# A three-part reordering in a two-block transformer kernel: attention scores, mixer pairs, release of the weight ring

**Profile.** How to read it: one execution, slowest core, us unless ns; L and a number is a source line. 1 busy time by engine, 2 the same in 40 slices (tenths; PEclk the granted TensorE clock), 3 DMA queues, 4 the chain that set the end, 5 groups by cost and what they waited for, 6 DMA issues and landing times. The chain is left out here.

```text
span 4163.6 us, 50828 instructions
## 1 busy us (share of the span) xinstructions
PE 3721.6 (89%) x21926; PEld 2385.5 (57%) x21926; DVE 1954.7 (47%) x2597; ACT 800.6 (19%) x1086; POOL 145.5 (3%) x168
## 2 busy tenths in 40 slices
PE   7999999899999999989969936799997739999996
PEld 3444478445667776667844413688886724444442
DVE  4334444324677777764446967555554450000001
ACT  2000000212444434440020134101101200000001
POOL 0000000000000000000000001011110000000000
PEclk9999999999999999999989956799998859999998
DMA  3011120200000000002021012411001327878775
GB/s 133 31 51 51 41 81 0 101 36 31 31 31 31 31 31 31 16 21 101 1 116 41 21 31 86 144 40 40 21 21 72 125 97 274 329 287 324 308 307 217
DMA packets 83413, 393.63 MB, mean 95 GB/s; under 512 B 17936, under 2 KB 45840, under 8 KB 64656
## 3 DMA queue, kind: packets, MB, share of 16 engines
q1 hardware_dynamic: 78608, 373.91, 23.3%
q0 software_dynamic: 4608, 16.78, 1.5%
HBM read 344.00 MB, written 46.66 MB: 94 GB/s over the span
## 5 line engine op out<-in xcount | busy, mean ns | idle before, releaser
L1212 PE MATMUL ps<-sb_ht,sb_ring 128*128 128x512 f32 x1024 | 444.5, 592 | 3.4 <-PEq L154 3.1
L2854 PE MATMUL ps<-sb_zt,sb_scr 128*128 128x512 f32 x1024 | 442.3, 592 | 1.1 <-ACT sb_scr L2918 1.1
L516 PE MATMUL ps<-sb_scr 128*128 128x256 f32 (+1 forms) x1248 | 408.5, 483 | 0.0
L2854 PEld LDWEIGHTS ps<-sb_zt,sb_scr 128*128 128x128 f32 x1024 | 194.5, 190 | 245.8 <-issue 244.4
L1212 PEld LDWEIGHTS ps<-sb_ht,sb_ring 128*128 128x128 f32 x1024 | 193.3, 190 | 241.6 <-issue 241.6
L516 PEld LDWEIGHTS ps<-sb_scr 128*128 128x128 f32 x1248 | 237.1, 190 | 161.9 <-issue 143.5
L516 PE MATMUL ps<-sb_ht,sb_scr 128*128 128x512 f32 (+1 forms) x736 | 273.6, 518 | 0.0
L516 PE MATMUL ps<-sb_ht,sb_ring 128*128 128x512 f32 x544 | 250.7, 606 | 16.6 <-PEq L154 16.6
L1315 PEld LDWEIGHTS ps<-sb_ring,sb_ht 128*128 128x128 f32 x2048 | 231.2, 192 | 7.7 <-issue 7.7
L2854 PE MATMUL ps<-sb_ring,sb_scr 128*128 128x512 f32 x512 | 226.9, 596 | 8.3 <-DMA sb_ring<-in_expert_gate 5.7
L2944 DVE TENSOR_SCALAR sb_scr<-ps,sb_par 128x1024 f32<-128x1024 f32 x16 | 20.5, 1284 | 449.1 <-PE ps L2854 449.1
(11 more groups left out here) (437 smaller groups left out, 5650.4 us busy)
## 6 DMA issues: line engine op xcount, KB each, us to landing
sb_ring<-in_expert_gate SPq DMA_DIRECT2D x32, 2048.0 KB, 14.2
sb_zt<-in_expert_up SPq DMA_DIRECT2D x32, 2048.0 KB, 18.2
sb_zt<-in_expert_down SPq DMA_DIRECT2D x32, 2048.0 KB, 7.6
sb_ring<-in_hgrn_heads SPq DMA_DIRECT2D x16, 1536.0 KB, 6.8
sb_ring<-in_pool_in SPq DMA_DIRECT2D x8, 2048.0 KB, 8.1
sb_zt<-rwkv_operands SPq DMA_DIRECT2D x16, 768.0 KB, 4.8
sb_ring<-in_mix_in SPq DMA_DIRECT2D x5, 2048.0 KB, 8.7
sb_scr<-in_x SPq DMA_DIRECT2D x16, 512.0 KB, 7.7
```

The costliest lines, as they stand in the source:

```text
L516: last = nc.tensor.matmul(out, lhsT=lhs[:, k, :], rhs=rhs[:, k, :], start=k == 0 and not add, stop=k == kt - 1, skip_group_check=add)
L1212: last = nc.tensor.matmul(M.ps[:, unit, half * 512:(half + 1) * 512], lhsT=w[:, k, cols], rhs=M.ht[:, k, half * 512:(half + 1) * 512], sta ...
L2854: last = nc.tensor.matmul(M.ps[:, unit, j * 512:(j + 1) * 512], lhsT=lhs[:, k, :], rhs=ww[:, k, :], start=k == 0, stop=k == KD - 1)
```

**Starting point.**

| what | value |
|---|---|
| median of 3 runs | 4167.41 us |
| profiled execution: its own time / span in the trace | 4165.39 / 4163.6 us |
| busy, TensorE / VectorE / ScalarE | 89% / 47% / 19% |
| end of the HGRN output projection and norm with memory keys | about 2087 to 2148 us |
| mixer projections | 2148.5 to 2423.5 us |
| VectorE / TensorE busy of the 50 us from 2350 | 47.3 / 40.8 us |
| `heads_prepare` | 2424.6 to about 2629 us |
| VectorE / TensorE busy of the 50 us from 2500, granted clock | 36.4 / 30.7 us, 0.70 |
| second mixer chunk: issued, median landing of the two mixer chunks issued here | 2139.4 us, 11.3 us |

**Computes.**

```python
def hgrn2_mixer(h, w_in, lb, norm_g, w_out):
    ...
    return (o * jax.nn.silu(gate)) @ w_out

def memory_cross_attention(q, mem_n, w_mk, w_mv):
    ...
    s = jnp.einsum('bqhd,bmhd->bhqm', qh, kh).astype(jnp.float32) * (HEAD_DIM ** -0.5)
    pr = jax.nn.softmax(s, axis=-1).astype(vh.dtype)
    o = jnp.einsum('bhqm,bmhd->bqhd', pr, vh)

def conformer_conv(pc, conv_w, conv_b, ln_g, ln_b):
    val, gate = jnp.split(pc, 2, axis=-1)
    u = val * jax.nn.sigmoid(gate)
    u = lax.conv_general_dilated(u, conv_w[:, None, :], ...)   # 31 taps, depthwise, 384 channels
    ...

def rwkv7_bidirectional(pr, ...):
    pf = token_shift_centred(pr, shift_mu)
    ...
    kk = kk * lax.rsqrt(jnp.sum(kk * kk, axis=-1, keepdims=True) + L2_EPS)
    for d, (wd, ad) in enumerate(((wdf, adf), (wdb, adb))):
        w = jnp.exp(-DECAY_SCALE * jax.nn.sigmoid(decay_w0[d] + jnp.tanh(wd) @ decay_up[d]))
        a = jax.nn.sigmoid(iclr_a0[d] + ad @ iclr_up[d])
        k_d = heads(k * (1.0 + (a - 1.0) * k_a))
        ...
```

**Patch.** First, in the output projections with four chunks, the ring is released at unit 4 of 8, not after the last. Second, the first pairs of the mixer projection are regrouped: each of the first three gives a value tile and its gate, from blocks in two chunks; taps on a tile may begin once its pair is done, 12 for each of pairs 1 to 4 and 9 for each later one, where before they began at pair 3 (13, 9, then 10). Both first chunks are waited for at the start, and the first product of pair 4 is no longer issued one pair ahead. Third, in `heads_prepare`, ScalarE takes the key norms (Ln, Exp) ahead of the second unit's sigmoids, VectorE's first scan no longer waits for the key norms' sums, and TensorE issues the scores of a tile ahead of the second rank product of a unit, or ahead of both.

```diff
--- before.py
+++ after.py
@@ -885,8 +885,13 @@
                 block_product(nc, d, X, B22, True).then_inc(p3_mm, 1)
                 if u + 1 < UNITS:
                     p2(u + 1)
-            pe.wait_ge(p3_mm, UNITS)
-            pe.sem_inc(W.used, chunks)
+                if chunks == 4 and u == TT // 2:
+                    pe.wait_ge(w_sums, 8)
+                    pe.wait_ge(p3_mm, TT // 2)
+                    pe.sem_inc(W.used, chunks)
+            if chunks == 2:
+                pe.wait_ge(p3_mm, UNITS)
+                pe.sem_inc(W.used, chunks)
 
         @block.vector
         def _(dve):
@@ -1656,15 +1661,19 @@
     mu0, mu1 = M.p("mu_prev"), M.p("mu_next")
     own = M.small[:, 32:32 + RT]
     PAIRS, RW0 = 10, 4
-    WHAT = ((("value", 2), ("gate", 0)), (("gate", 1), ("gate", 2)), (("value", 0), ("value", 1)),
-            (("query", 0), ("query", 1)))
+    WHAT = tuple((("value", j), ("gate", j)) for j in range(CT)) + ((("query", 0), ("query", 1)),)
+    PLACE = (((1, 2), (0, 1)), ((1, 3), (0, 2)), ((0, 0), (0, 3)), ((1, 0), (1, 1)))
 
     def blocks(q):
 
-        w = slot_view(M, (n0 + q // 2) % 2, KD, 512)
-        at = 2 * (q % 2 if q // 2 != 1 else 1 - q % 2)
-        a, b = (slice((at + j) * P, (at + j + 1) * P) for j in range(2))
-        return w[:, 0:4, a], w[:, 4:8, a], w[:, 0:4, b], w[:, 4:8, b]
+        if q < RW0:
+            (ca, a), (cb, b) = PLACE[q]
+        else:
+            ca = cb = q // 2
+            a, b = 2 * (q % 2), 2 * (q % 2) + 1
+        wa, wb = (slot_view(M, (n0 + x) % 2, KD, 512) for x in (ca, cb))
+        a, b = (slice(x * P, (x + 1) * P) for x in (a, b))
+        return wa[:, 0:4, a], wa[:, 4:8, a], wb[:, 0:4, b], wb[:, 4:8, b]
 
     def banks(q):
         return [bank(M, 4 * (q % 2) + j) for j in range(4)]
@@ -1694,7 +1703,9 @@
         @block.tensor
         def _(pe):
             def p1(q):
-                if q % 2 == 0:
+                if q == 0:
+                    W.wait(pe, n0 + 1)
+                if q == 0 or q >= RW0 and q % 2 == 0:
                     W.wait(pe, n0 + q // 2)
                 if q >= 2:
                     pe.wait_ge(first, q - 1)
@@ -1706,9 +1717,11 @@
                 S1, S2, S3, S4 = WS
                 T1, T2, T3, T4 = TS
                 a, b, c, d = banks(q)
-                if q + 1 < PAIRS:
+                if q == RW0:
+                    p1(q)
+                if q + 1 < PAIRS and q + 1 != RW0:
                     p1(q + 1)
-                if q >= 2 and q % 2 == 0:
+                if q == RW0 - 1 or q >= RW0 and q % 2 == 0:
                     pe.wait_ge(p3_mm, q)
                     pe.sem_inc(W.used, 1)
                 pe.wait_ge(w_sums, 4 * q + 2)
@@ -1764,7 +1777,9 @@
             def weight_sums(q):
                 a11, a12, a21, a22 = blocks(q)
                 S1, S2, S3, _ = WS
-                if q % 2 == 0:
+                if q == 0:
+                    W.wait(dve, n0 + 1)
+                if q == 0 or q >= RW0 and q % 2 == 0:
                     W.wait(dve, n0 + q // 2)
                 if q:
                     dve.wait_ge(p5_mm, q)
@@ -1806,12 +1821,14 @@
             nc.vector.tensor_scalar(own, own, -1.0, 1.0, ALU.mult, ALU.add).then_inc(ready, 1)
             dve.wait_ge(ready, 5)
 
-            todo = [(k, a) for k in range(CONV_K) for a in range(CT)]
-
-            def some_taps(n):
+            count = [0] * CT
+
+            def some_taps(n, ready=CT):
 
                 for _ in range(n):
-                    conv_tap(nc, M, dve, taps, *todo.pop(0))
+                    a = min(range(ready), key=lambda j: count[j])
+                    conv_tap(nc, M, dve, taps, count[a], a)
+                    count[a] += 1
 
             for q in range(PAIRS):
                 a, b, c, d = banks(q)
@@ -1820,32 +1837,32 @@
                     some_taps(1)
                     shift(2 * (q - RW0 - 1))
                     shift(2 * (q - RW0 - 1) + 1)
-                elif q == RW0 - 1:
-                    dve.wait_ge(first, RW0 - 1)
-                    dve.wait_ge(mixed, 5 * (RW0 - 1))
-                    dve.wait_ge(done, 2)
-                    for j in range(CT):
-                        mid = M.u[:, j, CPAD:CPAD + T]
-                        tt(mid, mid, val[:, j, :], ALU.mult).then_inc(glu, 1)
-                    dve.wait_ge(glu, CT)
-                ahead = (2, 2, 3, 2) if q >= RW0 else (2, 3, 4, 4) if q == RW0 - 1 else (0, 0, 0, 0)
+                elif 1 <= q < RW0:
+                    dve.wait_ge(first, q)
+                    dve.wait_ge(mixed, 5 * q)
+                    dve.wait_ge(done, q)
+                    mid = M.u[:, q - 1, CPAD:CPAD + T]
+                    tt(mid, mid, val[:, q - 1, :], ALU.mult).then_inc(glu, 1)
+                    dve.wait_ge(glu, q)
+                ready_tiles = min(q, CT)
+                ahead = (0, 0, 0, 0) if q == 0 else (3, 3, 4, 2) if q <= RW0 else (2, 2, 3, 1)
                 dve.wait_ge(kept, q + 1)
                 dve.wait_ge(p6_mm, q + 1)
                 tt(u2, u2, b, ALU.add).then_inc(mixed, 1)
-                some_taps(ahead[0])
+                some_taps(ahead[0], ready_tiles)
                 dve.wait_ge(p7_mm, q + 1)
                 dve.wait_ge(mixed, 5 * q + 1)
                 tt(u3, u2, c, ALU.add).then_inc(mixed, 1)
-                some_taps(ahead[1])
+                some_taps(ahead[1], ready_tiles)
                 dve.wait_ge(p5_mm, q + 1)
                 dve.wait_ge(mixed, 5 * q + 2)
                 tt(u3, u3, d, ALU.add).then_inc(mixed, 1)
                 if q + 1 < PAIRS:
                     weight_sums(q + 1)
-                some_taps(ahead[2])
+                some_taps(ahead[2], ready_tiles)
                 dve.wait_ge(p4_mm, q + 1)
                 tt(out(q, 1, 0), u2, c, ALU.add).then_inc(mixed, 1)
-                some_taps(ahead[3])
+                some_taps(ahead[3], ready_tiles)
                 dve.wait_ge(p3_mm, q + 1)
                 dve.wait_ge(mixed, 5 * q + 4)
                 tt(u2, u2, d, ALU.add).then_inc(mixed, 1)
@@ -1853,7 +1870,7 @@
                     last_weight_sum(q + 1)
             shift(RT - 2)
             shift(RT - 1)
-            some_taps(len(todo))
+            some_taps(CT * CONV_K - sum(count))
             for a in range(CT):
                 dve.wait_ge(taps[a], CONV_K)
 
@@ -2000,30 +2017,39 @@
                                             rhs=sq[:, a, half * 512:(half + 1) * 512], start=True, stop=True)
                 last.then_inc(ssq, 1)
             rank_up(1, 0)
+            pe.wait_ge(c_root, CT)
+            scores(0)
             rank_up(1, 1)
-            pe.wait_ge(c_root, CT)
             for n in range(6):
-                for k in (2 * n, 2 * n + 1):
-                    if 0 <= k - 2 < TT:
-                        turn(k - 2)
-                    if k < TT:
-                        scores(k)
-                    if 0 <= k - 3 < TT:
-                        output(k - 3)
-                    if k == TT:
-                        pe.wait_ge(ex, AH * TT)
-                        channel_sum([M.conv[:, a, :] for a in range(CT)]).then_inc(cn_mean, 1)
-                    if k == TT + 2:
-                        pe.wait_ge(cn_sq, CT)
-                        pe.wait_ge(cn_cen, CT)
-                        channel_sum(cn_tiles).then_inc(cn_var, 1)
-                    if 1 <= k < 7:
-                        store_item(k - 1)
+                k = 2 * n
+                if 0 <= k - 3 < TT:
+                    output(k - 3)
+                if 1 <= k < 7:
+                    store_item(k - 1)
+                if 0 <= k - 1 < TT:
+                    turn(k - 1)
+                if k + 1 < TT:
+                    scores(k + 1)
+                if k == TT:
+                    pe.wait_ge(ex, AH * TT)
+                    channel_sum([M.conv[:, a, :] for a in range(CT)]).then_inc(cn_mean, 1)
+                if 0 <= k - 2 < TT:
+                    output(k - 2)
+                if k + 1 < 7:
+                    store_item(k)
                 if n + 2 < 6:
                     pe.wait_ge(item_cp, min(2 * n + 1, 6))
                     rank_up(n + 2, 0)
+                if 0 <= k < TT:
+                    turn(k)
+                if k + 2 < TT:
+                    scores(k + 2)
+                if k == TT:
+                    pe.wait_ge(cn_sq, CT)
+                    pe.wait_ge(cn_cen, CT)
+                    channel_sum(cn_tiles).then_inc(cn_var, 1)
+                if n + 2 < 6:
                     rank_up(n + 2, 1)
-            output(TT - 1) if 2 * 6 - 1 - 3 < TT - 1 else None
             for p in range(CT):
                 pe.wait_ge(bo, 1 + p)
                 pe.wait_ge(aa, 6)
@@ -2085,14 +2111,13 @@
             act_(M.pf[:, 9, :], M.pf[:, 9, :], ACT.Tanh).then_inc(ranks, 1)
             act_(M.pf[:, 11, :], M.pf[:, 11, :], ACT.Sigmoid).then_inc(ranks, 1)
             sigmoids(0)
-            sigmoids(1)
-            act.wait_ge(sqd, 2)
```

(5 more changed lines are left out.)

**Forecast.** Stages end at barriers, so each part was priced by its own stage: TensorE paces the mixer, VectorE is fuller in the heads. Gains 22 + 28 + 6 = 56 us gave 4111 us; predicted 4112 us, range 4095 to 4138.

**Effect.** Change in run time: -1.5%.

The changed kernel takes 4104.78 us (median of 4 runs, 4102.59 to 4105.74), beside 4168.35 us for the kernel before in the same session. The ratio is 0.9847, with a 95% interval of 0.983 to 0.9864: 63.6 us, 1.5% faster. The profiled execution took 4104.28 us, its span is 4102.5 us, 61.1 us under that of before.

The account below looks back on a forecast made before the run.

Parts of the forecast that it names:

- Mixer: Mixer projections: 25 us of shifts and leftover taps after TensorE's last product go, about 3 us stand against; net 22 us.
- The step that all 93 taps fit behind the products: Mixer: the new counts place all taps behind products; VectorE's load stays under 24 us a pair, so TensorE should not stand.
- The 3 us set against the gain: Mixer: about 2 us for the second chunk needed at once, about 1 us for pair 4 not issued ahead.
- `heads_prepare`: Heads stage: VectorE, the fuller engine, waits less for scores and before the first scan; together 28 us.
- 20 us in the loop: Heads loop: scores follow only the first rank product and the turn; 6 to 7 us of each 11 us wait back.
- 8 us at the start: Heads start: the 13.7 us before the first scan go, less a table change and later second-unit sigmoids; 8 us net.
- one more table change of ScalarE: Heads start: ScalarE pays an additional table change, counted against the gain within the 8 us net; no size of its own.
- Ring: Weight ring: four megabytes of weights no longer land together with the memory rows; 6 us gained.
- The half ahead of the memory keys: Memory rows: about half of ScalarE's 12.5 us wait for them goes, 6 us.
- after the pooling projection I expect nothing: Ring release in the pooling projection: no gain expected after it.
- The strongest way to the other side: Mixer: taps ahead of needed sums make TensorE stand 7.7 us in each of nine pairs, 69 us; time about 4180 us.

**Why the prediction was right, and where it missed.**

The prediction was 4112 us, range 4095 to 4138, against 4104.8 us measured; its sum was 56 us, and 61 us (spans of the traces) to 64 us (medians) came. The main cause, as forecast, is idle time taken out at the ends of stages and in one loop: taps that had run alone behind the last product, 25 us of the mixer stage, and a shorter `heads_prepare`, 24.5 us. Two terms of the sum were too small, by 3.2 and 7.1 us, and one too large, by 3.5 us. That the total came within 7 us is in part luck, as these partly cancel and the 7.1 us are from a place where nothing was forecast.

**Mixer: forecast 22 us, measured 25.2.** The step that all 93 taps fit behind the products while TensorE still sets the pace held. From its first product to the end of its last, TensorE took 242.3 us before and 242.6 after, while the time from that end to the next stage fell from 33.8 to 8.2 us. With the counts of taps alone put back, the mixer stretch (from the issue of the second weight chunk to the next stage) grew by 26.0 us and the kernel took 4128.9 us. The 3 us set against the gain were the mis-sized part. The second chunk, now needed at once, was charged at 2 us. It landed 8.8 us after its issue, at 2135.35 us, and VectorE began at 2135.51 and TensorE at 2135.66 us, 9.1 us after the issue as before, so it cost 0.15 us at most. Pair 4, the fifth, whose first product is not issued ahead, was charged at 1 us; TensorE stands 0.3 us for its own product before it, its only wait inside the stage.

**`heads_prepare`: forecast 28 us, measured 24.5.** The forecast named 20 us in the loop and 8 us at the start. The start brought 9.5 us: with the loop alone put back the stage took 195.7 us, beside 205.2 before. About 2 of them may belong to the mixer, since TensorE stood 12 us ahead of the stage and no longer 37; beside the changed kernel with all of `heads_prepare` put back (203.1 us), where the pause is short too, the start brought 7.3 us, close to the 8 forecast. The forecast had set one more table change of ScalarE against it; the traces show two more loads of a table in the stage, 15 and not 13, of 1.28 us each. With `heads_prepare` put back whole, its 12 products for the key norms took 6.78 us against 8.16, and the first maximum came at 35.9 and not 37.8 us. The granted clock of the first 38 us was 0.63 in that run and 0.59 before, so the engine was at its lower level, 1.2 GHz, for less of that stretch.

In the loop the mechanism was right. TensorE's timeline before, for one unit: two rank products (L1927), the turn (L1966), the scores (L1954):

```profile
2512.54 3.78 PE L1927 MATMUL ps<-sb_zt,sb_ring 64*128 64x512 f32 x4 [6.64 <-ACT sb_ht L2083]
2518.86 3.78 PE L1927 MATMUL ps<-sb_zt,sb_ring 64*128 64x512 f32 x4 [2.54 <-ACT sb_scr L2049]
2522.57 1.97 PE L1966 MATMUL ps<-sb_con,sb_ring 128*128 128x128 f32 x8
2524.46 2.09 PE L1954 MATMUL ps<-sb_zt,sb_scr 64*128 64x256 f32 x8
```

and after, the scores (L1971) ahead of the second product (L1944):

```profile
2461.71 2.55 PE L1944 MATMUL ps<-sb_zt,sb_ring 64*128 64x512 f32 x4 [2.81 <-ACT sb_ht L2109]
2464.19 1.97 PE L1983 MATMUL ps<-sb_con,sb_ring 128*128 128x128 f32 x8
2466.09 2.09 PE L1971 MATMUL ps<-sb_zt,sb_scr 64*128 64x256 f32 x8
2467.97 3.62 PE L1944 MATMUL ps<-sb_zt,sb_ring 64*128 64x512 f32 x4
```

From the start of the first product to the end of the scores it is 14.0 us before (2512.54 to 2526.55) and 6.5 us after (2461.71 to 2468.18). Of these 7.5 us, 1.2 are the first product itself, 2.55 us beside 3.78; one unit earlier it still took 3.78. The three waits of about 11 us for scores, 33.5 us in all, shrank to 12.4 us, by 7.0 each, as forecast. What failed is the step from there to the stage. The forecast looked only at the tiles that had waited. Once these came sooner, the tiles between them waited too. VectorE's maxima, after:

```profile
2440.86 1.23 DVE L2159 TENSOR_REDUCE sb_small<-ps 128x4 f32<-128x1024 f32 x1 [4.68 <-PE ps L1971]
2456.44 1.23 DVE L2159 TENSOR_REDUCE sb_small<-ps 128x4 f32<-128x1024 f32 x1 [2.47 <-PE ps L1971]
2468.23 1.23 DVE L2159 TENSOR_REDUCE sb_small<-ps 128x4 f32<-128x1024 f32 x1 [4.03 <-PE ps L1971]
2483.71 1.23 DVE L2159 TENSOR_REDUCE sb_small<-ps 128x4 f32<-128x1024 f32 x1 [1.04 <-PE ps L1971]
2495.48 1.23 DVE L2159 TENSOR_REDUCE sb_small<-ps 128x4 f32<-128x1024 f32 x1 [3.67 <-PE ps L1971]
2510.92 1.23 DVE L2159 TENSOR_REDUCE sb_small<-ps 128x4 f32<-128x1024 f32 x1 [1.00 <-PE ps L1971]
```

The second, fourth and last of these had not waited before; they hold 4.5 us. By the seventh tile the order of the loop had won 17.3 us: 21.1 from the three waits, less 3.7 of new ones. A further 2.3 us went behind it, so that the loop brought 15.0 us where 20 were forecast. That is the term that was mis-sized. The sums of the convolution's norm (L2004) now queue behind a turn (L1983) that waits for a ScalarE copy. TensorE's timeline after:

```profile
2529.80 1.94 PE L1983 MATMUL ps<-sb_con,sb_ring 128*128 128x128 f32 x8 [3.66 <-ACT sb_ring L2103]
2531.54 6.88 PE L2004 MATMUL ps<-sb_zt,sb_con 128*128 128x512 f32 x12
```

VectorE, which had stood 0.2 us for those sums and then 3.3 us for the root of the norm, stood 4.8 us for the sums and no more for the root. With the 1.0 us of the eighth tile's maximum that makes the 2.3 us; it is added up from the waits and was not tried alone.

**Ring (the two weight slots, released halfway through the output projection): forecast 6 us, measured 13.1.** The half ahead of the memory keys was right: the memory rows landed in 4.4 us and no longer in 10.9, ScalarE's wait for them fell from 12.5 to 6.0 us, and the stretch by 6.5. The step that failed is "after the pooling projection I expect nothing", which brought 6.6 us. The forecast gave no reason for it. Nobody waits for the weights there, but the loads stood in the queue ahead of eight row stores, and the stage cannot end before these land: they took 14.4 us to land before and 5.5 after. With the ring released at the end again, the kernel took 4116.6 us and both gains were gone. With the release still at the end but the stores issued ahead of the loads, it took 4113.1 us, the stores landed in 5.5 us where they had taken 14.3, and TensorE waited for a chunk, not for the barrier. The Trainium skill, "DMA: Bandwidth & Descriptors", section "Queues, rings and completion order", says that each DMA engine takes the descriptors of a ring in the order they stand in it; the 14.3 and 5.5 us of this pair of runs agree.

**The strongest way to the other side** was that taps ahead of the sums would make TensorE stand, for 4180 us. It did not happen: the 242.6 us from TensorE's first product to its last, beside 242.3 before, leave no room for it.

**What to carry to other kernels.**

Look for an engine that finishes a stage alone, and ask whether its work can begin earlier, even if operands must be regrouped to make it ready; price it by what runs after the last product, not by the engine's load. Price a prefetch also by what stands behind it in the same queue: stores that a barrier waits for cost as much as loads that an engine waits for (6.6 and 6.5 us here). When a periodic wait is shortened, read the next link of the period too, since the operations between the waits may start to wait, as they did here.

**What the runs showed of the hardware.**

Changing ScalarE's table cost its bare load. The timeline of ScalarE after, at the key norms (Ln at L2116, Exp at L2119, Sigmoid at L2075):

```profile
2399.05 1.12 ACT L2077 ACTIVATE sb_scr<-ps,sb_par 128x1024 f32<-128x1024 f32 x1 [3.87 <-PE ps L1944]
2400.18 1.28 ACT L2116 ACT_TABLE_LOAD   x1
2405.68 3.12 ACT L2116 ACTIVATE sb_ring<-ps,sb_small 128x1024 f32<-128x1024 f32 x3 [4.21 <-PE ps L2016]
2408.82 1.28 ACT L2119 ACT_TABLE_LOAD   x1
2410.11 2.95 ACT L2119 ACTIVATE sb_ring<-sb_ring 128x1024 f32<-128x1024 f32 x3
2413.08 1.28 ACT L2075 ACT_TABLE_LOAD   x1
2414.38 1.11 ACT L2075 ACTIVATE sb_scr<-ps,sb_par 128x1024 f32<-128x1024 f32 x1
```

Each load begins 0.01 to 0.02 us after the activation before it. The next activation follows the second and third load at once: 1.3 us a change. The first ran while the engine waited for sums anyway, and cost nothing. The Trainium skill, "ScalarE: Activation LUTs", section "What ACT_TABLE_LOAD costs", gives 1283 ns for the load and 1380 ns more for a drain. The 1.28 us agree; no gap of 1.38 us stands beside the second and third load, and there the measurement decides. Behind the first the engine stood 4.2 us for sums, so it shows nothing either way.

Row stores and weight loads on one queue behaved as a line: 4 MB ahead moved the stores' median landing from 5.5 to 14.4 us, and from 5.5 to 14.3 us in the pair of kernels that differ only in where the loads are issued. And a pause of TensorE of 37 us in place of 12 us ahead of `heads_prepare` went with a granted clock of 0.59 in place of 0.63 in the stage's first 38 us and with a first maximum 1 to 2 us later. At the stage's end the kernels with the old order differed by 2.2 us that way and those with the new order by 1.0 us the other way, so no cost can be told apart there.
